# Dealing the last tile's 31 convolution taps among the steps of a recurrent mixer

### Which function is being tuned?

```python
u = h @ w_in
x_m, z, glu_a, glu_b = jnp.split(u, [...], axis=-1)
x_c = silu(causal_depthwise_conv(x_m, w_conv_m, b_conv_m))      # 4 taps
q, k, v = ...                                                   # per head, of x_c and x_m
gates = qkv @ w_gates + b_gates
ig, lf = gates[..., :H], log_sigmoid(gates[..., H:])
h_m = mlstm_chunkwise(q, k * Dh ** -0.5, v, ig, lf)             # needs cumsum(lf) and a running max
h_m = sigmoid(z) * group_layer_norm(h_m, H, g_mh)
a = glu_a * sigmoid(glu_b)
a = causal_depthwise_conv(a, w_dw, b_dw)                        # 31 taps
a = silu(group_layer_norm(a, N_CONV_GROUPS, g_cn, b_cn))
return concatenate([h_m, a], axis=-1) @ w_out
```

### Which lines change?

The last 31 entries of `VECTOR_TAPS` (tile 6) are no longer run ahead of the gates' rows. `mixer_order` gets entries `("vector", n)`, which only VectorE acts on: 5, then seven more groups of 3 or 4, and what is left (4) ahead of `norms(0, 6, 7)`. Bank 6, in which tile 6 accumulates, stays held until `out`; bank 7 is given back where both were. The number of taps and the arithmetic stay.

```diff
--- before.py
+++ after.py
@@ -175,25 +175,36 @@
             add("norm", i, step)
 
     norms(0, 0, 1)
+    order.append(("vector", 5))
     add("head", 0, 2)
     norms(1, 0, 1)
     order.append(("taps", 3))
     norms(0, 2, 3)
+    order.append(("vector", 3))
     add("head", 0, 3)
-    add("head", 1, 1, 2)
+    order.append(("vector", 3))
+    add("head", 1, 1)
+    order.append(("vector", 3))
+    add("head", 1, 2)
     norms(2, 0, 1)
     norms(1, 2, 3)
+    order.append(("vector", 3))
     add("head", 0, 4)
     add("head", 2, 0)
     add("head", 0, 5)
+    order.append(("vector", 3))
     norms(0, 4, 5)
     add("head", 1, 3)
-    add("head", 2, 1, 2)
+    order.append(("vector", 3))
+    add("head", 2, 1)
+    order.append(("vector", 4))
+    add("head", 2, 2)
     norms(2, 2, 3)
     norms(1, 4, 5)
     add("head", 1, 4)
     add("head", 3, 0)
     add("head", 1, 5)
+    order.append(("vector", CONV_G))
     norms(0, 6, 7)
     add("head", 2, 3)
     add("head", 3, 1, 2)
@@ -754,8 +765,7 @@
                             mm = pe.e.matmul(ps[32 * hd:32 * hd + 32, :], wg[:, 2 * s + m, :], qkv[s, hd, m][:, :],
                                              start=(s, m) == (0, 0), stop=(s, m) == (2, 1))
                 mm.then_inc(banks.close(bank), 1)
-                for u in range(2):
-                    banks.give_back(("conv", l, u), (tap, (l, 6 - u, CONV_G - 1)))
+                banks.give_back(("conv", l, 1), (tap, (l, 5, CONV_G - 1)))
                 feed.prefetch()
                 head(l, 0, 0)
                 ps = banks.take(("forget", l), (row_step, (l, "min")))
@@ -795,6 +805,7 @@
                     elif what == "norm":
                         conv_norm(l, *which)
                     elif what == "out":
+                        banks.give_back(("conv", l, 0), (tap, (l, 6, CONV_G - 1)))
                         for _ in range(which[0]):
                             next(steps)
                 for _ in steps:
@@ -1786,7 +1797,7 @@
                             dve.e.tensor_copy(qkv[s, hd, 0][:, :], banks.of["qkv", l, s, hd, 0][:, :]).then_inc(
                                 qkv_dve.mark(l, s, hd, 0), 1)
                         taps.run(6)
-                taps.run(len(VECTOR_TAPS))
+                taps.run(len(VECTOR_TAPS) - CONV_G - taps.n)
                 feed.prefetch()
                 ps_f = banks.of["forget", l]
                 dve.wait_ge(*full.at("forget", l))
@@ -1821,6 +1832,8 @@
                         head(l, *which)
                     elif what == "norm":
                         conv_norm(l, *which)
+                    elif what == "vector":
+                        taps.run(which[0])
                 for g in range(2):
                     gemm(f"w_out{l}", g, 2 * DT)
                 gate_columns(g_mixo[l], p[:, G_POST_MIX:G_POST_MIX + 8], mod[l][:, 16:24], c)
```

### What did one profiled run look like?

How to read it: one execution, slowest core, us unless ns; L and a number is a source line. 1 busy time by engine, 2 the same in 40 slices (tenths; PEclk the granted TensorE clock), 3 DMA queues, 4 the chain that set the end, 5 groups by cost and what they waited for, 6 DMA issues and landing times.

```text
span 2700.1 us, 28656 instructions
## 1 busy us (share of the span) xinstructions
PE 2419.1 (90%) x11181; PEld 1849.9 (69%) x11181; DVE 1003.2 (37%) x1872; ACT 1008.0 (37%) x1651; POOL 1116.0 (41%) x616
## 2 busy tenths in 40 slices
PE   5999679899999989976888999997997898999997
PEld 2777447667777758754666777784786666888886
DVE  1378953131012139996313101114221573203322
ACT  2335464343323233555534332324222563422223
POOL 1347624433343534872353334353432321444443
PEclk6999899899999989988998999997998998999998
DMA  6544301335444333220032343332221211343331
GB/s 210 190 159 145 102 1 34 107 126 182 160 161 152 94 94 91 86 74 0 32 109 94 125 141 110 124 94 86 63 63 54 55 25 32 94 126 102 92 103 47
DMA packets 157974, 265.71 MB, mean 98 GB/s; under 512 B 27792, under 2 KB 35472, under 8 KB 157840
## 3 DMA queue, kind: packets, MB, share of 16 engines
q1 hardware_dynamic: 149488, 249.53, 28.7%
q10 hardware_dynamic: 8352, 14.35, 1.6%
HBM read 255.46 MB, written 8.39 MB: 98 GB/s over the span
## 4 chain that ended last, share of the span: by engine, by line
PE 77%; DVE 11%; ACT 6%; POOL 3%; issue 2%; DMA 1%; SPq 0%; DVEq 0%; ACTq 0%; POOLq 0%
PE bank L562 23%; PE bank L564 22%; PE bank L563 22%; DVE bank L1744 4%; PE bank L532 2%; DVE acc L1770 2%; POOL w_lo L2115 1%; DVE y L1649 1%; PE bank L671 1%; POOL conv_acc L2161 1%; PE bank L852 1%; PE bank L838 1%; DVE x_all L1643 1%; PE bank L690 1%; PE bank L544 1%
## 5 line engine op out<-in xcount | busy, mean ns | idle before, releaser
L2115 POOL TENSOR_TENSOR w_lo<-w_raw,w_hi 128x1024 fp32r<-128x1024 f32 x344 | 814.9, 2391 | 1060.3 <-ACT w_hi L1035 1059.8
L562 PE MATMUL bank<-h_hi,w_lo 128*128 128x512 f32 x1728 | 697.9, 404 | 65.6 <-POOL w_lo L2115 36.8
L563 PE MATMUL bank<-h_lo,w_hi 128*128 128x512 f32 x1728 | 679.9, 393 | 0.0
L564 PE MATMUL bank<-h_hi,w_hi 128*128 128x512 f32 x1728 | 679.9, 393 | 0.0
L1035 ACT ACTIVATE w_hi<-w_raw 128x1024 fp32r<-128x1024 f32 x344 | 341.3, 1040 | 836.4 <-PE bank L564 815.0
L562 PEld LDWEIGHTS bank<-h_hi,w_lo 128*128 128x128 f32 x1728 | 328.1, 190 | 191.2 <-issue 115.0
L564 PEld LDWEIGHTS bank<-h_hi,w_hi 128*128 128x128 f32 x1728 | 328.5, 190 | 71.0
L563 PEld LDWEIGHTS bank<-h_lo,w_hi 128*128 128x128 f32 x1728 | 329.1, 190 | 66.3 <-issue 3.1
L1744 DVE SCALAR_TENSOR_TENSOR bank<-a_pad,params,bank 128x512 f32<-128x512 f32 x406 | 276.0, 749 | 2.1
L562 PE MATMUL bank<-f_hi,w_lo 128*128 128x512 f32 x512 | 203.6, 398 | 7.7 <-DVE columns L1589 7.7
L564 PE MATMUL bank<-f_hi,w_hi 128*128 128x512 f32 x512 | 201.2, 393 | 0.0
(11 more groups left out here) (287 smaller groups left out, 3225.1 us busy)
## 6 DMA issues: line engine op xcount, KB each, us to landing
w_raw<-in_w_in SPq DMA_DIRECT2D x144, 512.0 KB, 3.8
w_raw<-in_w_ff SPq DMA_DIRECT2D x128, 512.0 KB, 4.3
w_raw<-in_w_ada SPq DMA_DIRECT2D x96, 512.0 KB, 4.8
w_raw<-in_w_out SPq DMA_DIRECT2D x32, 512.0 KB, 3.9
w_raw<-in_w_mod SPq DMA_DIRECT2D x24, 512.0 KB, 5.5
x_spill<-x_all ACTq DMA_DIRECT2D x3, 2048.0 KB, 11.2
x_old<-x_spill ACTq DMA_DIRECT2D x2, 2048.0 KB, 9.4
w_raw<-in_w_out_attn SPq DMA_DIRECT2D x8, 512.0 KB, 3.7
```

The source lines that it names most:

```text
L562: pe.e.matmul(ps, w_lo[t][:, c0:c0 + P], hi, start=first, stop=False, skip_group_check=True)
L563: pe.e.matmul(ps, w_hi[t][:, c0:c0 + P], lo, start=False, stop=False, skip_group_check=True)
L564: return pe.e.matmul(ps, w_hi[t][:, c0:c0 + P], hi, start=False, stop=last, skip_group_check=True)
L2115: pool.e.tensor_tensor(w_lo[t][:, place], raw[s][:, 0:size], w_hi[t][:, place].bitcast(F32), ALU.subtract).then_inc(raw_free[s], 1)
```

### What were the times without the change?

| what | us |
|---|---|
| median of three runs (2691.94 to 2694.17) | 2693.65 |
| profiled execution, its own time | 2701.69 |
| its span in the trace | 2700.1 |
| TensorE (PE) busy, 90% of the span | 2419.1 |
| VectorE (DVE) busy, 37% | 1003.2 |
| ScalarE (ACT) busy, 37% | 1008.0 |
| GpSimd (POOL) busy, 41% | 1116.0 |
| taps of line 1744 among the twenty costliest groups: 406 of 749 ns each | 276.0 |

### Faster or slower?

Run time stayed within half a per cent, down by 0.23%.

The kernel takes 2687.88 us (median of 20 runs, 2678.67 to 2692.82) against 2693.35 us before (20 runs, 2689.59 to 2696.85): a ratio of 0.9977, 95% interval 0.9969 to 0.9985. It is 5.5 us faster, where 25 were forecast.

What follows compares the result with a forecast made beforehand. The prediction took in-order TensorE to be held by VectorE's run of taps. Taking that off the path gave 45 us gross, less 20 us charged among the heads: net -25 us, 2,668 us, 8 times in 10 between 2,654 and 2,682 us.

Steps and rivals of the forecast that it cites:

- 45 us for the one and 20 us for the other: Both layers: 45 us gross gain from rows starting earlier, less 20 us charged for taps returning among the heads.
- the taps bounded the start of the rows: Ahead of the heads: VectorE's solid run of 29 taps in 22.92 us holds TensorE; the gates' rows begin only after it.
- everything behind comes 24 and 21 us earlier: After the rows: everything comes about 24 us earlier in the first layer and 21 us in the second, 45 us gross.
- the last four taps cost most of some 10 us a layer: Tile 6's mean waits for about 3.2 us of taps ahead of head 2's value products, put some 10 us later.
- the charge of 10 us a layer: Among the heads: 10 us charged per layer, 20 us in all, against the gross gain.
- The way to the other side: Seven banks and taps stretch each head's chain by 7 us or more, 25 us a layer: 2,700 us; slower had 0.04.
- one bank fewer adds little, as the steps before are mostly drained by then: Among the heads: holding one bank adds little, since the steps before are mostly drained; no size of its own given.
- The groups of taps before the last: First five (4.0 us) fit a 4.96 us gap; 13 ahead of head 2's products, about 10 us, exceed 3.39 us idle.

### Why was the prediction wrong?

**The main cause.** Over both layers the change won 38.6 us ahead of the heads (from the last third of the gates' products to the first of the gates' rows) and lost 37.0 us among them (from there to the first product of the output). The prediction had 45 us for the one and 20 us for the other. The largest single loss is the place of the last four taps: with only that group moved ahead of the scaling of tiles 4 and 5, and nothing else changed, the heads took 15.9 us less and the kernel 2671.76 us, 20 us under the kernel before on the same chip (2692.00 us), where the change as made gains 5.5 us. In the change TensorE stands 7.58 and 10.14 us before tile 6's mean, and head 2's products queue behind that mean. With 29 of the 31 taps left out, the wait at that place was still 8.28 us for one tap of 0.74 us: the tap stands on VectorE behind head 1's gating and a scaling that waits for ScalarE, so all of that became a condition of TensorE's next step. The missing bank costs another 10.3 us, the taps' time 2.3, and 8.5 us are left, which lie where TensorE's clock is low. (In another order of the edits the shares differ: with 29 taps left out first, that gives 10.3 us, and the place of the one tap left 7.9.)

**That the taps bounded the start of the rows: right.** TensorE's waits of 23.29 and 21.04 us are gone.

**That everything behind comes 24 and 21 us earlier: too large.** The rows came 21.9 and 16.7 us earlier. In the first layer the prediction carried over the 5.24 us from the last tap to the rows. But ScalarE had done its table load (1.28 us) and a weight split (2.00 us) while the taps ran; now they stand between the gates' products and the rows, and VectorE waits 7.81 us. In the second layer the rows began right at the end of the taps, so the 31 taps' 24.6 us were gained, less the same wait of 7.81 us; TensorE's 21 us were not the measure.

**That the last four taps cost most of some 10 us a layer: right in place and about right in size** (6.5 and 9.4 us less with that group moved). But the charge of 10 us a layer was meant for all losses, and these were 17.2 and 19.8 us. The way to the other side that the prediction named, seven banks and taps ahead of every head's statistics at 25 us a layer, was nearer in size.

**That one bank fewer adds little, as the steps before are mostly drained by then: this step failed.** With 29 of tile 6's 31 taps left out and the last one early, the kernel took 2665.06 us with seven banks and 2655.84 us with eight, and the heads took 10.3 us less over both layers. With seven banks the second transpose of a head's result takes a bank that the next head's scores held until VectorE had multiplied them into `p_t`; in the change as made the taps stand ahead of `p_t`, and TensorE waits 3.05, 3.53 and 1.75 us there in the first layer. What the eighth bank gives beside all 31 taps is not shown. The kernel that had both took 2684.69 us, but its taps, accumulated in SBUF, took 29.1 us in the first layer instead of 23.4. The Trainium skill ("Perfetto Trace Analysis", section Matmul Optimizations) advises to ensure that all 8 PSUM banks are leveraged. Here the eighth is worth the 10.3 us of the kernels without the 29 taps.

The groups of taps before the last, which the prediction gave no charge of their own, cost little by themselves: leaving out 29 taps, with the last one early, took 2.3 us from the heads, and 6.7 us from the median of the whole kernel.

**What the prediction did not count: TensorE's clock.** In the kernel with 29 taps left out, the last tap early and eight banks, the heads still took 8.5 us more than before the change, over both layers. In the second layer 14 value products of head 1 and 14 of head 2 took 5.95 and 5.98 us there instead of 3.31 each, at a granted clock of 0.54 and 0.53 of the full 2.4 GHz, so mostly at the lower level of 1.2 GHz; the kernel before had 1.00. That is 5.3 us; ahead of them this layer is 2.4 us faster than before the change, so its heads are 3.0 us longer. In the first layer the value products of both heads together lose 4.9 of 5.5 us against the kernel before, which had a low clock there itself. The rows that come early play a part in head 0: TensorE idles 2.9 and 2.5 us for row results with little between, and four products for the means then took 3.78 us instead of 1.98. In the kernel before, the scores behind the wait of 21.04 us paid as well (7.03 us instead of 4.48). The Trainium skill ("TensorE: Matmul & The Clock Gate", Part 1) says that the clock follows how busy TensorE has been; the means and the scores agree. For the value products of heads 1 and 2 no row shows what differs: in the second layer the idle times ahead of head 1's 14 products are 1.82, 2.34, 0.47 and 0.66 us with the low clock and 1.83, 2.33, 0.47 and 0.97 us with the full one. Why the clock is low there stays open.

**Not isolated by a run:** in the second layer TensorE starts the output product only after 5.37 us of idling, with no releaser in the trace, in every kernel that holds the bank until then; in the first layer the change waits 2.18 us there. So the loss is some 3 us, as an estimate from these two. The likely cause is again the missing bank. The output product takes four banks at once, and with seven in the turns one of the four can be the bank of head 3's first value result. VectorE frees that bank with the first `y_t` of head 3:

```profile
1305.04 0.51 DVE L1682 TENSOR_SCALAR y_t<-bank,misc 128x256 f32<-128x256 f32 x1
```

It ends at 1305.55 us, and the product starts at 1305.86. In the other three such kernels too the product starts 0.31 or 0.32 us behind the end of that operation.

### What carries over to other kernels?

A small operation dealt into an in-order queue makes whatever waits for it wait for everything ahead of it in that queue. When work is moved off a critical stretch, look for its last consumer and ask what stands ahead of the last piece on its engine; the 0.74 us tap behind which TensorE waited 8 us held it up no longer one gap earlier. And price such filling gap by gap: a gap is free only as far as the filling ends before the thing comes that the engine waits for. Four taps (3.1 us) ahead of the scaling of tiles 4 and 5 left VectorE 2.39 us of waiting there; seven taps (5.50 us) ahead of head 2's `p_t`, where VectorE had idled 3.39 us before the change, left none, and TensorE waited 3.53 us for that `p_t`.

### What did the runs show that was not expected?

Leaving work out did not make the kernel faster than putting it elsewhere: without 29 taps 2678.72 us, with all of them and the last four one gap earlier 2671.76 us. And an edit meant to test one thing changed another: to free the eighth bank, tile 6's taps were accumulated in SBUF instead of PSUM, and 31 of them then took 29.1 us instead of 23.4 in the first layer. The slow ones are those that started while an operation of GpSimd ran; they took 1.0 to 1.6 us, the others 0.75. A kernel that is to price one resource has to be looked at for what else became slower.
